# First feature blocks on rows without their token scale, in an eight-core hybrid retention and differential-attention step

## The chip, the cores and the metric

One Trainium2 chip, eight cores, one program on all of them. The metric is device time in microseconds of the slowest core. TensorE is called PE, VectorE DVE, ScalarE ACT, GpSimd POOL and SyncE SP, as in the profile.

## What is computed

One layer of a streaming encoder on 1024 prompt rows and 32 sample rows of width 1024. Cut to what matters for the change:

```python
def rms_norm(x, g):                     # float32
    y = x * lax.rsqrt(jnp.mean(x * x, axis=-1, keepdims=True) + EPS)
    return y * g

h = rms_norm(x, lp['g_mix'])
z = h @ lp['w_in']
rq, rk, rv, rg, dq, dk, dv, ga, gb = jnp.split(z, SPLIT_IDX, axis=-1)
rq = rope(rq, pos); rk = rope(rk, pos) * RET_DK ** -0.5
# retention on rq, rk, rv; differential attention on normed and rotated dq, dk and dv;
# both branches gated, projected, added to x; then a ConvFFN and a per-layer embedding gate
```

The token scale `rsqrt(mean(x*x) + EPS)` is one number for each row, so it can be applied to the rows of x or, as well, to the rows of a product x @ w. The gains `g_mix` belong to columns of x and have to be in before the product.

## The kernel before

**Split.** Each core owns 128 prompt rows (tile OWN) and 34 sample rows (tile ET); together they are the 162 columns of `xo` (features on the partitions). The seven other prompt tiles ("past" tiles, `xt`) are needed for keys alone, and each core projects all of them.

**Two ways of projecting.** For own rows `blocks` (L624) multiplies one group of weights (rk, rq, dk0, dq0, dk1, dq1, four blocks m of 128 columns each, eight k) with `ho`, the normed own rows, in float32; the result is feature-major in two PSUM banks, `features_out` (L986, ACT) copies it to `fm`, and `rows_of` (L642) turns it to token rows. For past tiles `project` (L652) takes three products of split numbers: `w_hi` (weights times `g_mix`, rounded to fp32r by ACT, `key_high` L1081), `w_lo` (the rest, DVE, `key_low` L1357), `xs_hi` (rows rounded by ACT, `tile_high` L1095) and `xs_lo` (the rest, POOL, `tile_low` L474). Each tile comes in two halves of four k, through a ring of three buffers. The past rows go in without their token scale: `scaled` (L1007, ACT) applies it where the product is copied out of PSUM to `z`.

**The start.** SP issues `xo` (L388), then the four blocks of the rk weights (L395), then past tiles 0 and 1 (L400). POOL issues the first part of the constants, 29 KB with `g_mix` (L472). PE runs 12 products of ones (WARM_UP, L606), sums the squares of the own rows (L609 to L611, bank 7), and runs 12 more. ACT takes the root (L985), DVE the reciprocal (L1349) and makes `ho` in eight steps (L1350), each with gain and scale in it. Then PE starts `blocks(0)` on rk.

**The order.** The work is written out by hand. PE follows STEPS: blocks rk, past tiles 0 to 3 (items 0 to 3), blocks rq, own keys (4), tile 4 (5), ET keys (6), tiles 5 and 6 (7, 8), own queries (9), blocks dk0, ET queries (10), blocks dq0, and on. ACT, DVE and POOL walk the same list. After item 1 PE sums the squares of tiles 0 to 2 and of the own rows as columns (`token_squares`, L615); ACT and DVE turn these into `inv` (`token_roots`, `token_scales`); `scaled(0)` waits for them. Then each item of rk goes ACT `scaled`, DVE rotation (L1446 to L1452, `rope_done`), and DVE squares of a later tile (`summed_squares`, L1367) between the items. `blocks(f)` waits for `fm_ev`, so that the banks of the group before have been copied out; in ACT's list `features_out(2)` stands behind `scaled(8)`, `scaled(9)`, a copy and half of `key_high(2)`.

## Time and profile before

| | us |
|---|---|
| runs before: median (lowest, highest) of 3 | 668.18 (649.36, 668.51) |
| the profiled execution | 649.14 |
| its span, core 3, the slowest | 647.4 |
| spans of the eight cores | 644.2 to 647.4 |
| PE busy | 637.8 (99%) |
| DVE, ACT, POOL busy | 337.9, 231.8, 104.3 |

The profile is of one execution on its slowest core. The time of an execution is its span and 1.74 us around it. Stretches below are microseconds from the span's start.

### The profile page before, as it was taken

Reading aid. Unit: us, or ns where it says so; the run is one execution under the profiler, and the core shown is the slowest. Engines: PE = TensorE matmul, PEld = TensorE weight load, DVE = VectorE, ACT = ScalarE, POOL = GpSimd, SP = SyncE. Lnnn points to the kernel's source line nnn. Section 1 sums busy time; section 2 is a strip of 40 time slices with the busy share of each in tenths; the row PEclk is TensorE's granted clock in tenths of the full one; section 3 lists DMA queues with packets and bytes.
Section 4 is the critical chain, followed back from the end, with each engine's and each line's share of the span. In section 5 each row is a group of like instructions: output and inputs, shape, how many; then the busy total and the mean of one; then the engine's idle time right before and its main releaser. Section 6 shows DMA issues by size and latency. Waiting matters only on the chain.

```text
span 647.4 us, 11034 instructions; the slowest of 8 cores (644.2 to 647.4 us)
## 1 busy us (share of the span) xinstructions
PE 637.8 (99%) x4454; PEld 583.6 (90%) x4454; DVE 337.9 (52%) x671; ACT 231.8 (36%) x607; POOL 104.3 (16%) x155
## 2 busy tenths in 40 slices
PE   7999999999999999999999999999999999999997
PEld 7888998898889888987878899999999999999997
DVE  4878858866997220167878731203312455653103
ACT  1753446565675431124352545301000332331012
POOL 0567303513540001120000000000000100000100
PEclk9999999999999999999999999999999999999999
DMA  8736203411646005633354400033688788777892
GB/s 228 220 132 193 67 4 113 136 33 33 175 138 227 2 1 180 227 133 143 131 185 141 168 29 1 1 109 132 236 281 295 269 284 284 278 255 247 284 304 115
DMA packets 19442, 103.81 MB, mean 160 GB/s; under 512 B 2242, under 2 KB 2786, under 8 KB 12096
## 3 DMA queue, kind: packets, MB, share of 16 engines
q1 hardware_dynamic: 17856, 96.39, 45.4%
q0 software_dynamic: 1536, 6.73, 2.9%
q8 instruction: 35, 0.57, 0.4%
q14 instruction: 15, 0.12, 0.1%
HBM read 100.19 MB, written 2.92 MB: 159 GB/s over the span
## 4 chain that ended last, share of the span: by engine, by line
PE 95%; DMA 3%; DVE 2%; issue 0%; ACT 0%; DVEq 0%; POOLq 0%
PE ps L583 91%; PE ps L686 2%; DMA cst<-in_cst 2%; DMA wbuf<-in_w 1%; PE ps L648 1%; PE ps L822 1%; PE ps L828 0%; DVE e_e L1566 0%; DVE e_own L1566 0%; DVE x_lo L1539 0%; DVE inv_b L1349 0%; ACT x_hi L1226 0%; DVE xr L1665 0%; DVE e_e L1565 0%; DVE e_own L1565 0%
## 5 line engine op out<-in xcount | busy, mean ns | idle before, releaser
L583 PE MATMUL ps<-ho,wbuf 128*128 128x136 f32 (+1 forms) x1024 | 131.1, 287 | 0.7 <-DVE ho L1351 0.7
L583 PEld LDWEIGHTS ps<-ho,wbuf 128*128 128x128 f32 x1024 | 127.2, 189 | 1.3 <-issue 1.1
L583 PE MATMUL ps<-xn,wbuf 128*128 128x136 f32 x832 | 97.0, 279 | 0.0
L583 PEld LDWEIGHTS ps<-xn,wbuf 128*128 128x128 f32 x832 | 96.7, 190 | 0.0
L481 POOL TENSOR_TENSOR xs_lo<-xt,xs_hi 128x512 fp32r<-128x512 f32 x42 | 66.3, 1590 | 108.4 <-ACT xs_hi L1109 108.4
L583 PE MATMUL ps<-w_hi,xs_hi 128*128 128x512 f32 x168 | 68.0, 405 | 0.0
L583 PE MATMUL ps<-w_hi,xs_lo 128*128 128x512 f32 x168 | 66.0, 393 | 0.0
L583 PE MATMUL ps<-w_lo_dk,xs_hi 128*128 128x512 f32 x112 | 44.3, 395 | 0.0
L583 PE MATMUL ps<-hid,wbuf 128*128 128x136 f32 x352 | 40.9, 279 | 0.0
L583 PEld LDWEIGHTS ps<-hid,wbuf 128*128 128x128 f32 x352 | 40.8, 190 | 0.0
L583 PEld LDWEIGHTS ps<-w_hi,xs_lo 128*128 128x128 f32 x168 | 31.6, 188 | 7.5
L583 PE MATMUL ps<-a_t,x_hi 128*128 128x272 f32 (+1 forms) x128 | 38.1, 298 | 0.0
L583 PEld LDWEIGHTS ps<-w_hi,xs_hi 128*128 128x128 f32 x168 | 31.6, 188 | 6.9
L583 PE MATMUL ps<-a_t,x_lo 128*128 128x272 f32 (+1 forms) x128 | 36.7, 287 | 0.0
L583 PE MATMUL ps<-a_low,x_hi 128*128 128x272 f32 (+1 forms) x128 | 36.7, 287 | 0.0
L1308 ACT ACTIVATE cv<-u,cst 128x134 f32<-128x134 f32 x44 | 19.5, 491 | 46.2 <-DVE u L1630 46.2
L1109 ACT ACTIVATE xs_hi<-xt 128x512 fp32r<-128x512 f32 x42 | 25.5, 629 | 16.0 <-PE ps L583 16.0
L583 PE MATMUL ps<-k_t,q_t 128*128 128x512 f32 (+1 forms) x80 | 30.4, 526 | 0.0
L1024 ACT ACTIVATE sq_z<-ps,st 128x128 f32<-128x128 f32 x56 | 19.8, 366 | 28.9 <-PE ps L583 28.9
L583 PEld LDWEIGHTS ps<-k_t,q_t 128*128 128x128 f32 x80 | 14.5, 189 | 15.7 <-issue 15.4
L1638 DVE SCALAR_TENSOR_TENSOR cv<-u,cst,cv 128x134 f32<-128x134 f32 x88 | 27.3, 350 | 0.8
L1626 DVE TENSOR_TENSOR u<-ps,inv_b 128x272 f32<-128x272 f32 x22 | 9.7, 442 | 30.9 <-PE ps L583 30.9
(254 smaller groups left out, 1083.0 us busy)
## 6 DMA issues: line engine op xcount, KB each, us to landing
wbuf<-in_w SPq DMA_DIRECT2D x55, 1024.0 KB, 5.2
wbuf<-in_w SPq DMA_DIRECT2D x32, 512.0 KB, 5.0
wbuf<-in_w SPq DMA_DIRECT2D x16, 704.0 KB, 5.6
xt<-in_x_past SPq DMA_DIRECT2D x7, 512.0 KB, 7.6
x_rows<-in_x_rows SPq DMA_DIRECT2D x7, 512.0 KB, 4.0
cst<-in_cst POOLq DMA_DIRECT2D x1, 2023.5 KB, 10.1
x_rows<-in_x_rows SPq DMA_DIRECT2D x1, 1024.0 KB, 6.0
cst<-in_cst SPq DMA_DIRECT2D x1, 768.0 KB, 5.9
```

The source lines that it names most:

```text
L481: pool.tensor_tensor(lo[:, :, :], xt[:, tile, half * HALF:(half + 1) * HALF, :], hi[:, :, :].bitcast(F32), ALU.subtract).then_inc(S["xsl_d ...
L583: return pe.matmul(out, lhs, rhs, start=start, stop=stop)
L648: last = pe.transpose(ps[0:r, bank, m * P:(m + 1) * P], fm[:, f % 2, m, tile_cols(tile)], ident)
L686: last = pe.transpose(ps[:, 3 + j % 2, m * P:m * P + r], src[0:r, m * P:(m + 1) * P], ident[0:r, 0:r])
L822: pe.transpose(out[:, E:QW], e_own[:, map_slot(h, 0), (b + 1) * P:(b + 2) * P], ident)
L1024: last = act.activation(sq_z[0:r, cut], src[:, cut], ACT.Square, scale=token_scale, accum_out=st[0:r, 64 + 4 * (j % 2) + m:65 + 4 * (j % 2 ...
L1109: act.activation(x_ring[j % X_RING][0][:, :, :], xt[:, tile, half * HALF:(half + 1) * HALF, :], ACT.Copy).then_inc(S["xsh_done"], 1)
L1308: act.activation(cv[:, g % 3, half, 2:Q], u[:, g % 3, half, 2:Q], ACT.Identity, bias=col("conv_b", j), scale=col("conv_w", 4 * FT + j)).th ...
L1626: dve.tensor_tensor(u[:, g % 3, :, :], pair_bank(5 + g % 3), bc(inv_b[:, 0, 0:Q], 2), ALU.mult).then_inc(S["u_cp"], 1)
L1638: last = dve.scalar_tensor_tensor(v, u[:, g % 3, half, tap:Q - 2 + tap], col("conv_w", tap * 2 * FT + 2 * g + half), v, ALU.mult, ALU.add)
```

## The change

1. SP issues the first constants ahead of `xo`; POOL no longer does.
2. As soon as `xo` and `g_mix` are there, ACT (k 0 to 3) and DVE (k 4 to 7) make `ho` as rows times gain, without the token scale. `blocks(0)` (rk) waits for these.
3. The two runs of warm-up products become one; the sum of the own squares goes behind `blocks(0)` on PE (`own_squares`), the root behind `features_out(0)` on ACT (`own_root`).
4. DVE multiplies `ho` by the scale (`own_normed`: a reciprocal and one product over all eight k) after the rotation of item 1. `blocks(1)` waits for it. The own and ET keys of rk get their scale in `scaled`.
5. The rk weights are split for the past tiles in two pairs of blocks (`first_key_high`, `first_key_low`, 128x256 each), the first pair when blocks 0 and 1 have landed; ACT's order is first pair, first half tile, second pair, second half tile.

```diff
         @block.sync
+            sp.dma_start(cst[:, 0:CST_PARTS[0]], t["cst"][:, 0:CST_PARTS[0]]).then_inc(c_in[0], 16)
             sp.dma_start(xo[:, :, :], t["x_e"]).then_inc(S["x_own_in"], 16)
         @block.gpsimd
-            load_small(0)
         @block.tensor
-            for _ in range(WARM_UP):
+            for _ in range(2 * WARM_UP):
                 mm(ps[:, 0, 0:P], ones[:, :], ones[:, :], True, True)
-            pe.wait_ge(S["sqo_done"], 1)
-            for k in range(KT // 2):
-                last = mm(ps[:, 7, 0:QW], ones[:, :], sq_half[:, k, :], k == 0, k == KT // 2 - 1)
-            last.then_inc(S["ssq_b_done"], 1)
-            for _ in range(WARM_UP):
-                mm(ps[:, 0, 0:P], ones[:, :], ones[:, :], True, True)
+            def own_squares():
+                pe.wait_ge(S["sqo_done"], 1)
+                for k in range(KT // 2):
+                    last = mm(ps[:, 7, 0:QW], ones[:, :], sq_half[:, k, :], k == 0, k == KT // 2 - 1)
+                last.then_inc(S["ssq_b_done"], 1)
             def token_squares(batch):
+                if not batch:
+                    pe.wait_ge(S["rt_own"], 1)
             def blocks(f, name):
+                if f == 1:
+                    pe.wait_ge(S["ho_done"], 1)
                         if f == 0 and m == 0:
-                            pe.wait_ge(S["ho_done"], k + 1)
+                            pe.wait_ge(S["gx_act" if k < HALF else "gx_dve"], k % HALF + 1)
             def project(n):
-                        pe.wait_ge(S["wl_done"], KT * (g // 2) + k + 1)
+                        if g:
+                            pe.wait_ge(S["wl_done"], KT * (g // 2 - 1) + k + 1)
+                        else:
+                            pe.wait_ge(S["wl_first"], KT + k + 1)
                     blocks(n, STREAM[n][0])
                     if n == 0:
+                        own_squares()
         @block.scalar
+            act.wait_ge(c_in[0], 16)
             act.wait_ge(S["x_own_in"], 16)
+            for k in range(HALF):
+                act.activation(ho[:, k, :], xo[:, k, :], ACT.Copy, scale=col("g_mix", k)).then_inc(S["gx_act"], 1)
             act.activation(sq_own[:, 0:HALF, :], xo[:, 0:HALF, :], ACT.Square).then_inc(S["sqo_act"], 1)
-            act.wait_ge(S["ssq_b_done"], 1)
-            act.activation(inv_b[:, 0, :], ps[:, 7, 0:QW], ACT.Sqrt, ...).then_inc(S["rt_own"], 1)
+            def own_root():
+                act.wait_ge(S["ssq_b_done"], 1)
+                act.activation(inv_b[:, 0, :], ps[:, 7, 0:QW], ACT.Sqrt, ...).then_inc(S["rt_own"], 1)
-                token_scale = inv[:, tile:tile + 1] if tile < OWN else 1.0
+                token_scale = inv[0:r, tile:tile + 1] if tile < OWN or g == 0 else 1.0
+            def first_key_high(j):
+                w, ms = blocks_of("rk"), slice(2 * j, 2 * j + 2)
+                act.wait_ge(block_in["rk"][2 * j], 16)
+                act.wait_ge(block_in["rk"][2 * j + 1], 16)
+                for k in range(KT):
+                    act.activation(four(w_hi, k)[:, ms, :], w[:, k, ms, :], ACT.Copy, scale=col("g_mix", k)).then_inc(S["wh_first"], 1)
-            key_high(0, range(HALF))
+            first_key_high(0)
             tile_high(0)
+            first_key_high(1)
             tile_high(1)
-            key_high(0, range(HALF, KT))
             past_squares(0)
             features_out(0)
+            own_root()
             tile_high(2)
         @block.vector
+            dve.wait_ge(c_in[0], 16)
+            for k in range(HALF, KT):
+                dve.tensor_scalar(ho[:, k, :], xo[:, k, :], col("g_mix", k), None, ALU.mult).then_inc(S["gx_dve"], 1)
-            dve.wait_ge(S["rt_own"], 1)
-            e(dve.reciprocal(inv_b[:, 0, :], inv_b[:, 0, :]))
-            for k in range(KT):
-                dve.scalar_tensor_tensor(ho[:, k, :], xo[:, k, :], col("g_mix", k), inv_b[:, 0, :], ALU.mult, ALU.mult
-                                         ).then_inc(S["ho_done"], 1)
+            def own_normed():
+                dve.wait_ge(S["rt_own"], 1)
+                e(dve.reciprocal(inv_b[:, 0, :], inv_b[:, 0, :]))
+                dve.wait_ge(S["fm_done"], 2)
+                dve.tensor_tensor(ho[:, :, :], ho[:, :, :], bc(inv_b[:, 0, :], KT), ALU.mult).then_inc(S["ho_done"], 1)
+            def first_key_low(j):
+                w, ms = blocks_of("rk"), slice(2 * j, 2 * j + 2)
+                for k in range(KT):
+                    dve.wait_ge(S["wh_first"], KT * j + k + 1)
+                    dve.scalar_tensor_tensor(four(w_lo["rk"], k)[:, ms, :], w[:, k, ms, :], col("g_mix", k),
+                                             four(w_hi, k)[:, ms, :].bitcast(F32), ALU.mult, ALU.subtract).then_inc(S["wl_first"], 1)
-            key_low(0)
+            first_key_low(0)
+            first_key_low(1)
...
                     dve.tensor_tensor(d4[:, :, 1, :], d4[:, :, 1, :], r4[:, :, 1, :], ALU.add).then_inc(S["rope_done"], 1)
+                if n == 1:
+                    own_normed()
                 if n < NB - EARLY:
                     summed_squares(EARLY + n)
```

SP's waits for slots that rk leaves, and its wait for `ho_done` ahead of rv1, follow the new counters.

## Rows read from the trace of the kernel before

**Rows 1.** Chain of waits, 0 to 40 us: start, duration, what held it
```profile
1.29 10.18 DMA cst<-in_cst
...
13.37 26.79 PE ps L583 x146
```

**Rows 2.** Windows: busy time (count) of PE, PEld, DVE, ACT, POOL; clock, DMA share, GB/s
```profile
13.37:60.00 46.63, 46.63 (x270) 41.23 (x271) 37.67 (x67) 25.45 (x54) 27.20 (x33) 1.00 0.58 188
```

**Rows 3.** SP issues, timeline: start, duration, queue, line
```profile
0.75 0.37 SPq L388 DMA_DIRECT2D xo<-in_x_e  x1
1.17 0.42 SPq L395 DMA_DIRECT2D wbuf<-in_w  x1
...
5.12 1.48 SPq L400 DMA_DIRECT2D xt<-in_x_past  x1
```

**Rows 4.** Issues to landing: count, KB, median us (these of Rows 3, and POOL's)
```profile
xo<-in_x_e SPq DMA_DIRECT2D x1, 648.0 KB, 6.1
wbuf<-in_w SPq DMA_DIRECT2D x1, 512.0 KB, 9.2
cst<-in_cst POOLq DMA_DIRECT2D x1, 29.0 KB, 10.2
...
xt<-in_x_past SPq DMA_DIRECT2D x1, 512.0 KB, 11.8
```

**Rows 5.** PE, timeline, 0 to 24 us
```profile
1.68 5.23 PE L583 MATMUL ps<-ones 128*128 128x128 f32 x24 [1.68 <-DVE ones L1334]
8.63 1.37 PE L583 MATMUL ps<-sq_half,ones 128*128 128x162 f32 x8 [1.72 <-DVE sq_half L1342]
9.84 2.84 PE L583 MATMUL ps<-ones 128*128 128x128 f32 x24
13.37 9.16 PE L583 MATMUL ps<-ho,wbuf 128*128 128x162 f32 x64 [0.69 <-DVE ho L1351]
...
22.50 0.48 PE L583 MATMUL ps<-w_hi,xs_hi 128*128 128x512 f32 x1
```

**Rows 6.** ACT, timeline: first weights, first half tiles
```profile
15.81 2.56 ACT L1093 ACTIVATE w_hi<-wbuf,cst 128x512 fp32r<-128x512 f32 x4 [5.38 <-DMA wbuf<-in_w]
18.28 1.14 ACT L1109 ACTIVATE xs_hi<-xt 128x512 fp32r<-128x512 f32 x2
```

**Rows 7.** DVE, timeline: own rows; squares of tiles 3 and 4
```profile
6.87 0.83 DVE L1340 TENSOR_TENSOR sq_own<-xo 128x648 f32<-128x648 f32 x1 [5.13 <-DMA xo<-in_x_e]
11.64 1.16 DVE L1349 RECIPROCAL inv_b<-inv_b 128x162 f32<-128x162 f32 x1
...
41.33 0.42 DVE L1372 TENSOR_TENSOR sq_ring<-sq_ring 128x256 f32<-128x256 f32 x1
...
44.07 0.68 DVE L1371 TENSOR_TENSOR sq_ring<-sq_ring 128x512 f32<-128x512 f32 x1
44.78 1.41 DVE L1372 TENSOR_TENSOR sq_ring<-sq_ring 128x256 f32<-128x256 f32 x1
```

**Rows 8.** POOL, timeline: half tiles before and after item 1
```profile
18.98 3.15 POOL L481 TENSOR_TENSOR xs_lo<-xt,xs_hi 128x512 fp32r<-128x512 f32 x2 [16.98 <-ACT xs_hi L1109]
...
44.06 1.85 POOL L481 TENSOR_TENSOR xs_lo<-xt,xs_hi 128x512 fp32r<-128x512 f32 x1 [3.99 <-ACT xs_hi L1109]
```

**Rows 9.** PE, timeline: starts of blocks rq and of blocks dq0
```profile
46.17 7.66 PE L583 MATMUL ps<-ho,wbuf 128*128 128x136 f32 x64
...
82.57 0.70 PE L583 MATMUL ps<-ho,wbuf 128*128 128x136 f32 x4
```

**Rows 10.** Waits of ACT and DVE, 37.5 to 82.5 us: total, times, longest
```profile
ACT z L1033 <- issue: 18.4, 4, 7.1
...
DVE rot L1446 <- ACT z L1033: 6.3, 5, 1.3
```

**Rows 11.** ACT, timeline: item 8, and the copy ahead of blocks dq0
```profile
77.85 1.14 ACT L1033 ACTIVATE z<-ps,st 128x128 f32<-128x128 f32 x4 [3.09 <-issue]
...
81.96 0.79 ACT L992 ACTIVATE fm<-ps 128x324 f32<-128x324 f32 x2
```

More of the change, by code:

```diff
@@ L333, in bc @@
             return v.unsqueeze(1).broadcast_to([v.shape[0], n, v.shape[1]])
-        names = """x_own_in sqx_done ones_done fm_zero xsh_done xsl_done wh_done wl_done half_done dh_done dl_done xph_done xpl_done al_done xh_done xl_done sqo_act lam_cp f_acc p_acc sg_in ssq_done ssq_b_done lam_prod rt_tok rt_own inv_done xg_done ho_done lam_sum lam_exp lam_done
+        names = """x_own_in sqx_done ones_done fm_zero xsh_done xsl_done wh_first wl_first wh_done wl_done half_done dh_done dl_done xph_done xpl_done al_done xh_done xl_done sqo_act lam_cp f_acc p_acc sg_in ssq_done ssq_b_done lam_prod rt_tok rt_own inv_done gx_act gx_dve ho_done lam_sum lam_exp lam_done
             proj z_done zn_done tables_done z_free sq_done rt_done rope_done tr_done tr_ev gate_ev sqo_done fm_done fm_ev gated og_done sqt_done
@@ L359, in used_up @@
             if before in (1, 3):
-                return [(S["fm_done"], 2 * before), (S["wl_done"], KT * (before + 1) // 2)]
+                return [(S["fm_done"], 2 * before), (S["wl_first"], 2 * KT) if before == 1 else (S["wl_done"], KT)]
             if before <= len(GROUPS):
@@ L449, in _ @@
                 if name == "rv1":
-                    sp.wait_ge(S["ho_done"], KT)
+                    sp.wait_ge(S["ho_done"], 1)
                     sp.wait_ge(S["rope_done"], LAST_PAST)
@@ L980, in _ @@
             act.activation(st[:, 60:61], ones[:, 0:1], ACT.Sqrt)
+            act.wait_ge(c_in[0], 16)
             act.wait_ge(S["x_own_in"], 16)
+            for k in range(HALF):
+                act.activation(ho[:, k, :], xo[:, k, :], ACT.Copy, scale=col("g_mix", k)).then_inc(S["gx_act"], 1)
             act.activation(sq_own[:, 0:HALF, :], xo[:, 0:HALF, :], ACT.Square).then_inc(S["sqo_act"], 1)
-            act.wait_ge(S["ssq_b_done"], 1)
-            act.activation(inv_b[:, 0, :], ps[:, 7, 0:QW], ACT.Sqrt, bias=eps[:, :], scale=1.0 / D).then_inc(S["rt_own"], 1)
+            def own_root():
+                act.wait_ge(S["ssq_b_done"], 1)
+                act.activation(inv_b[:, 0, :], ps[:, 7, 0:QW], ACT.Sqrt, bias=eps[:, :], scale=1.0 / D).then_inc(S["rt_own"], 1)
             def features_out(f):
@@ L1079, in past_squares @@
                 act.activation(sq_ring[:, b % SQ_RING, :, :], xt[:, b, :, :], ACT.Square).then_inc(S["sqx_done"], 1)
-            def key_high(g, ks):
-                if g == 0:
-                    for landing in block_in["rk"]:
-                        act.wait_ge(landing, 16)
-                    act.wait_ge(c_in[0], 16)
-                else:
-                    _, first, _, _, _, landings = UNITS[GROUPS[g]]
-                    act.wait_ge(w_landed[first], 16 * landings)
-                    act.wait_ge(S["proj"], ITEMS_OF[g - 2][-1] + 1)
+            def first_key_high(j):
[4 more added lines that the diff above has]
+                    act.activation(four(w_hi, k)[:, ms, :], w[:, k, ms, :], ACT.Copy, scale=col("g_mix", k)).then_inc(S["wh_first"], 1)
+            def key_high(g, ks):
+                _, first, _, _, _, landings = UNITS[GROUPS[g]]
+                act.wait_ge(w_landed[first], 16 * landings)
+                act.wait_ge(S["proj"], ITEMS_OF[g - 2][-1] + 1)
                 w = blocks_of(GROUPS[g])
@@ L1342, in _ @@
             dve.tensor_tensor(sq_half[:, :, :], sq_own[:, 0:HALF, :], own_sq, ALU.add).then_inc(S["sqo_done"], 1)
[L1344 removed]
             dve.tensor_scalar(c("g_dn"), c("g_dn"), 1.0 - LAM_INIT, None, ALU.mult)
             dve.tensor_tensor(lam_part[:, 0:2], c("lam")[:, 0:2], c("lam")[:, 2:4], ALU.mult).then_inc(S["lam_prod"], 1)
[L1348 to L1352 removed]
+            def own_normed():
[3 more added lines that the diff above has]
+                dve.tensor_tensor(ho[:, :, :], ho[:, :, :], bc(inv_b[:, 0, :], KT), ALU.mult).then_inc(S["ho_done"], 1)
+            dve.wait_ge(S["sqo_done"], 1)
             e(dve.tensor_tensor(sq_own[:, 0:2, :], sq_half[:, 0:2, :], sq_half[:, 2:4, :], ALU.add))
             dve.tensor_tensor(sq_t[:, 0:QW], sq_own[:, 0, :], sq_own[:, 1, :], ALU.add).then_inc(S["sqt_done"], 1)
+            def first_key_low(j):
[4 more added lines that the diff above has]
+                                             four(w_hi, k)[:, ms, :].bitcast(F32), ALU.mult, ALU.subtract).then_inc(S["wl_first"], 1)
             def key_low(g):
                 w = blocks_of(GROUPS[g])
[L1360 to L1361 removed]
+                dve.wait_ge(S["fm_done"], 2 * g + 2)
                 for k in range(KT):
[L1363 removed]
+                    dve.wait_ge(S["wh_done"], KT * (g // 2 - 1) + k + 1)
                     dve.scalar_tensor_tensor(four(w_lo[GROUPS[g]], k), w[:, k, :, :], col("g_mix", k),
```

4 lines of the change are left out of this document (removed).

## The prediction, made before the changed kernel was run

> **What bounds the kernel now.** I read the chain of waits first. It holds two pieces that matter here: the first constants, 10.18 us in flight, and from 13.37 us on PE without a break [rows 1]. The busy time by stretch says the same: between 13.37 and 60 us PE is busy for all of the 46.63 us, at a granted clock of 1.00, the higher of its two levels (2.4 GHz) [rows 2]. So the program is a start of 13.37 us and then a PE that never waits. A change at the start can win at most what it takes off these 13.37 us, 2.1% of the span, and only what stays won until PE would have to wait elsewhere.
>
> What ends last at the start is the constants: issued at 1.29 us on POOL's queue and landed 10.2 us later, at 11.5, with the reciprocal (1.16 us) and the first step of `ho` behind them [rows 4, 7]. The rows `xo` are there at 0.75 + 6.1 = 6.85 us, the first rk block at 1.17 + 9.2 = 10.37, past tile 0 at 5.12 + 11.8 = 16.92 [rows 3, 4]. ACT's first weight copy starts at 15.81 as the last rk block lands [rows 6]. Once constants and root are off the way, the first rk block is late next.
>
> **The start of PE.** The constants now go ahead of `xo` on SP. Their bytes were in the engines before rk's second block anyway, so rk's first block moves by nothing to one issue (0.37 to 0.42 us, [rows 3]); I take 0.2 and land it at 10.57. Gain without scale: four steps on ACT and four on DVE, behind `xo` at about 7.1 us. Eight steps with a scale in them take under 0.4 us each on DVE (PE's first product starts 0.57 us after the reciprocal's end at 12.80 with one of them between, [rows 5, 7]), so even at that price they end by 8.7, under the cover of the landing. The warm-up products in one run: the first 24 end at 6.91, the next 24 at 2.84 us, as they ran from 9.84 [rows 5]: 9.75, also covered. So `blocks(0)` starts at about 10.65 instead of 13.37: 2.72 us. Its other blocks don't hold it: each takes 9.0 / 4 = 2.25 us, and the landings of blocks 0 to 3 are (15.8 − 10.4) / 3 = 1.8 us apart on average.
>
> The sum of the own squares moves from idle time to PE's path behind these blocks: from 8.63 to the next product at 9.84 it is 1.21 us [rows 5]. Left of the gain: 2.72 − 1.21 = **1.5 us**. Its bounds: 1.2 if rk lands a whole issue later and 0.1 more is lost at a block, 1.8 if it lands no later.
>
> **Tile 0, its weights and rows.** `project(0)` would start at 22.50 − 1.5 = 21.0. ACT does the first pair of blocks (eight 128x256 copies) when block 1 has landed, at about 12.8. A 128x512 copy takes 2.56 / 4 = 0.64 us [rows 6]; half-width ones are between 0.32 and 0.64, and I take 0.37, near half: 3.0 us, to 15.8. Then the first half tile, held by past tile 0 at 17.1, 0.6 us; the second pair from 17.7 to 20.7; the second half tile to 21.3. POOL makes the low half in 3.15 / 2 = 1.58 us [rows 8]: 19.3 and 22.9. PE wants these at 21.0 and, 12 products on, at 23.8. DVE follows ACT's second pair one copy behind, held by POOL for up to 1.6 us, while PE needs a k only every 0.7 us. Nothing here is late; if the copies cost 0.64, the second half tile is ready at 25.8 and PE loses 2.0 us. SP's next issues wait for the first half tile and come 1.1 us earlier. The root behind `features_out(0)` is 0.4 us on ACT before a half tile with over 1 us to spare. Items 0 to 2 and the token squares then run 1.5 us earlier than before.
>
> **The scale of the own rows.** This is the bill. `own_normed` stands on DVE behind the rotation of item 1, which ended at 44.07 [rows 7] and now ends at 42.57. Behind it wait the squares of tile 4, the rotation of item 2 and all that follows. The reciprocal is 1.16 us and a gap. The product of 128x1296 with two SBUF inputs is not in the trace: 128x648 took 0.83 and 128x512 0.68 [rows 7], so 1.1 ns an element, 0.83 + 648 x 1.1 ns = 1.54 us. Bounds: 1.2 if it ran at half the price, 2.6 if POOL holds it up once. Together 2.74 us, so `ho` is whole at 45.3 at the earliest.
>
> POOL does hold DVE up. The 128x256 sum is 0.42 us alone (at 41.33), but 1.41 at 44.78, while POOL worked from 44.06 to 45.91; it ended 0.28 us behind POOL's end [rows 7, 8]. POOL's half tile now starts at about 42.6 and ends at 44.2 to 44.4; the product, ready at 43.8, runs to 45.7 or so. The sum that paid this 1.0 us before no longer does. So the added time on DVE is 2.74 + 0.6 − 1.0 = 2.3 us with the stall handed over, 2.74 without, 3.8 if one more stall falls in. I take **2.4**.
>
> The Trainium skill ("SBUF — State Buffer", section "SBUF: two separate sides") says that a DVE operation with two SBUF inputs and a GpSimd operation that reads SBUF share a port pair as an exclusive lock, which whoever starts first keeps for its whole instruction. The trace agrees at 44.78. By that rule the product could also hold POOL for its own 1.5 us; by a mere slowdown it would stretch by some tenths and POOL with it. With the rule the sum is +0.8 to +0.9, without it 2.74 − 1.5 = +1.2.
>
> **What waits for it.** First PE: it would be at `blocks(1)` at 46.17 − 1.5 = 44.67 [rows 9] and waits for `ho` until 45.75, some 1.1 us. That alone leaves 0.4 us of the gain. Second, a chain that the chain of waits doesn't show, since PE just covers it. From item 0's rotation on, DVE waits five times and each time for ACT's copy, 6.3 us in all, and ACT's four longest waits, 18.4 us, are laid to "issue", where the code has it wait for `inv_done` from DVE [rows 10]. So DVE and ACT hand each other the work from tile to tile with no gap until `scaled(8)` starts at 77.85; behind it stand ACT's two copies, half of `key_high(2)`, and `features_out(2)` at 81.96, whose first half ends near 82.36 [rows 11]. `blocks(3)` needs that and starts at 82.57 [rows 9]: a spare of 0.1 to 0.2 us. The chain begins 1.5 us earlier, with PE's token squares, and becomes 2.4 us longer; ACT's scale on own and ET keys adds nothing that I can see. So `blocks(3)` starts 2.4 − 1.5 = **0.9 us later** than before, less at most 0.2. After it ACT waits for PE again, and PE runs on as before.
>
> Sum: 649.14 + 0.9 = 650.0 us, against the profiled execution. Of the runs shown, the lowest (649.36) is like it; two stand at 668.2 and 668.5, so the median is 2.9% above the profiled execution. The forecast is for an execution like the profiled one. Own range of this case: 648.7 to 652.1, from the scale at 1.8 us and the start at 1.8 to the scale at 3.8 and the start at 1.2, with 0.4 us of a run's own spread at each end.
>
> **Rivals.**
> The gain stays. For it: PE has no wait at all from 13.37 to 60 [rows 2], and stalls of DVE may fall in its 6.3 us of waiting. Against it: the spare at `blocks(3)`. With DVE's chain no later than PE, only the wait at `blocks(1)` counts, or not even that: 649.14 − 1.5 to 649.14 − 0.4, about 648.1. Chance 0.2.
>
> The start doesn't move as far. For it: the constants in front of `xo`, with small rows, could cost more than an issue, and their 10.2 us in flight [rows 4] are unexplained; if rk lands only as late as PE now starts, less what `own_squares` takes, the start gives nothing. Against it: 29 KB beside 648. Then 649.14 + 2.4 = 651.5, or 652.7 with the squares on the path as well. Chance 0.17.
>
> PE falls to its lower pace. The change makes PE wait at `blocks(1)` and `blocks(3)`, some 1.1 us each. The first 24 products, after PE had stood idle, took 5.23 us, the second 24 took 2.84, 1.84 times less [rows 5]. If each wait cost what the start cost, that is 2 x 2.39 us: 649.14 + 0.9 + 4.8 = 654.8, slower than before; if the lower pace held for over 15.5 us of work, 0.84 of that passes 13 us and the time 663. It decides once a wait is longer than those that did no harm: 1.72 us behind 6.91 and 0.69 behind 12.68 were followed by the fast pace [rows 5]. Chance 0.04, half of it beyond 13 us.
>
> The forecast itself has 0.54, what I have not seen 0.05, on either side.
>
> **How the numbers follow.** 650.0 is the likeliest case. The low end, 646.5, is the first rival with 1 us of spread. The high end takes in the second and third rival and the two runs at 668, since nothing in the profile says in which group a median of the changed kernel's runs falls: 668.5 + 0.9 and rounded, 670. No case gets past 2% faster (636), as the whole start is 13.37 us; 2% (13 us) is about what a measurement of this kernel can tell from no change. Faster 0.01, same 0.96, slower 0.03 (the long form of the third rival and a share of the unseen).
>
> **What would show it.** Right: first product of `blocks(0)` near 10.6 us, `project(0)` near 21.0, `own_normed`'s product of 1.4 to 2.6 us, a wait of PE for DVE's `ho` of about 1.1 us near 44.7, and `blocks(3)` near 83.4 with a wait for ACT's `fm`; from there the old order at a fixed distance. Wrong: a PE without waits between 10.6 and 90 us (first rival), a first product after 12 us (second), products on `ho` 0.2 us apart after a wait (third), a wait of PE in tile 0 for `w_lo` or `xs_lo`.

## The result, and the profile after

Changed kernel: 668.38 us median of 4 runs (668.05 to 669.14). Kernel before, beside it: 658.77 (647.83 to 668.51). Ratio 1.0306, 95% interval 1.0275 to 1.0338: slower; 650.0 and "same" had been forecast. The ratio sets the changed kernel's executions, all near 668, against only those of the kernel before that stayed near 648 (649.36 and 647.83); of the plain medians it is 1.015. In every execution of the changed kernel the mean granted clock of six or all eight cores was near 0.954; the profiled one shows it as 0.81 for some 160 us. Run again on two chips where most executions stayed at 1.00 on all cores, the changed kernel took 649.9 and 650.5 us, 1.0036 (1.0022 to 1.0049) and 1.0030 (1.0018 to 1.0041) times the kernel before. So there are two effects, some 18 us of clock and some 2 us of the change, and the profiled execution shows both: cores 0 and 1 had the full clock (spans 646.2 and 647.9 us), cores 2 to 7 had not (665.4 to 666.3). Windows of core 3, columns as in [rows 2], with the granted clock third from the end:

```profile
10.00:16.00 6.00, 6.00 (x45) 6.00 (x44) 3.38 (x9) 4.33 (x11) 0.31 (x1) 0.98 0.92 311
16.00:20.00 4.00, 4.00 (x27) 4.00 (x25) 3.96 (x8) 4.00 (x10) 1.56 (x2) 0.81 0.82 272
20.00:100.00 80.00, 80.00 (x413) 71.80 (x412) 57.36 (x104) 34.57 (x81) 34.77 (x43) 0.81 0.35 108
100.00:170.00 70.00, 70.00 (x349) 61.53 (x348) 45.80 (x67) 36.24 (x135) 20.02 (x15) 0.81 0.21 66
170.00:185.00 15.00, 15.00 (x71) 12.30 (x70) 9.10 (x15) 8.43 (x35) 7.11 (x4) 0.92 0.31 87
185.00:640.00 455.00, 454.04 (x3327) 419.89 (x3326) 209.62 (x447) 139.22 (x337) 36.50 (x86) 1.00 0.53 175
```

The clock goes down at about 16 us and comes back within 170:185. PE is busy without a gap in the stretches around the fall; it waited for nothing, not even ahead of its first blocks (core 3, PE, timeline):

```profile
9.07 9.66 PE L583 MATMUL ps<-ho,wbuf 128*128 128x162 f32 x64
```

At 0.81 it does 413 instructions in 20:100, where core 1 does 453 although that core also waits. Behind 185 us both cores are at 1.00.

For the change itself core 1 is read (647.9 us; before, the same core had 644.5). PE, timeline, as in [rows 5, 9] (a group cut by the end of the view shows fewer products: `blocks(1)` and `blocks(3)` have 64 each):

```profile
10.61 9.10 PE L583 MATMUL ps<-ho,wbuf 128*128 128x162 f32 x64 [1.13 <-DMA wbuf<-in_w]
19.55 1.26 PE L583 MATMUL ps<-sq_half,ones 128*128 128x162 f32 x8
20.65 0.28 PE L583 MATMUL ps<-st,ones 128*128 128x2 f32 x2
...
45.16 7.65 PE L583 MATMUL ps<-ho,wbuf 128*128 128x136 f32 x64 [0.56 <-issue]
...
83.55 2.67 PE L583 MATMUL ps<-ho,wbuf 128*128 128x136 f32 x21 [1.18 <-ACT fm L1004]
```

The same places of core 1 before the change:

```profile
11.03 9.00 PE L583 MATMUL ps<-ho,wbuf 128*128 128x162 f32 x64
19.87 0.28 PE L583 MATMUL ps<-st,ones 128*128 128x2 f32 x2
...
43.67 6.50 PE L583 MATMUL ps<-ho,wbuf 128*128 128x136 f32 x54
...
80.10 6.15 PE L583 MATMUL ps<-ho,wbuf 128*128 128x136 f32 x51
```

The blocks begin 0.42 us earlier, and the own squares behind them make the token squares that open `project(0)` 0.78 later (19.87 to 20.65). At `blocks(1)` PE, now waiting, is 1.49 behind, at `blocks(3)` 3.45: the 3.4 us of the span. The waits of PE from 0 to 100 us behind its first instruction, where core 1 before had 0.2 us for `sq_half` and no other. The one laid to "issue" is that of `blocks(1)`, which by the code waits for `ho_done`; the product that sets it ended at 45.06:

```profile
PE ps L583 <- ACT fm L1004: 1.2, 1, 1.2
PE ps L583 <- DMA wbuf<-in_w: 1.1, 1, 1.1
PE ps L583 <- issue: 0.6, 1, 0.6
PE ps L583 <- ACT z L1045: 0.5, 1, 0.5
```

The chain of waits of the changed kernel, core 1, which answers [rows 1], no longer goes through PE up to 83 us; it comes from ACT's item 8, and that, by the code, from the token scale that DVE made:

```profile
75.74 3.10 issue
78.84 0.13 ACT z L1045
...
83.08 0.34 ACT fm L1004
83.42 0.14 issue
83.55 13.22 PE ps L583 x88
```

Here "issue" is ACT waiting for `inv_done`, as in [rows 10]; DVE's last step of that scale ended at 78.75. DVE, timeline, core 1 after the change; these answer to [rows 7]:

```profile
42.02 0.42 DVE L1479 TENSOR_TENSOR dkp<-dkp,rot 128x256 f32<-128x256 f32 x1
42.36 1.16 DVE L1368 RECIPROCAL inv_b<-inv_b 128x162 f32<-128x162 f32 x1
43.55 1.51 DVE L1370 TENSOR_TENSOR ho<-ho,inv_b 128x1296 f32<-128x1296 f32 x1
44.98 0.94 DVE L1397 TENSOR_TENSOR sq_ring<-sq_ring 128x512 f32<-128x512 f32 x1
...
53.55 0.15 DVE L1408 RECIPROCAL st<-st 128x1 f32<-128x1 f32 x1
```

And core 1 before:

```profile
41.24 0.42 DVE L1452 TENSOR_TENSOR dkp<-dkp,rot 128x256 f32<-128x256 f32 x1
41.58 0.68 DVE L1371 TENSOR_TENSOR sq_ring<-sq_ring 128x512 f32<-128x512 f32 x1
...
50.77 0.15 DVE L1382 RECIPROCAL st<-st 128x1 f32<-128x1 f32 x1
```

Item 1's rotation ends 0.78 later, as PE does. The scale takes 42.36 to 44.98, 2.62 us. From there to the token scale (the reciprocal on `st`) it is 8.57 us instead of 9.19: 0.62 less of stalls by POOL. Token scale: 50.77 to 53.55, +2.78 = 0.78 + 2.62 − 0.62; and 0.67 more by `blocks(3)`.

One length on PE sums this up: from its first product of the token squares in `project(0)` (`st,ones`, 19.87 and 20.65 above) to the first of `blocks(3)`. Before it is 60.23 us on core 1, and 60.17 to 60.22 on five others, 60.76 on two that already waited for `fm`. After it is 62.90 on core 1; in a repeat at full clock (`again`) 62.89 to 62.92 on seven cores, and 63.32 on the eighth, whose product took 1.84 us in place of 1.51. So the length grows by 2.7 us where PE had no wait before, and by about 2.1 where it already waited. What varies more from core to core is the start:

| us, mean of 8 cores (range) | before, profiled | changed (`again`) |
|---|---|---|
| `blocks(0)` | 11.52 (10.85 to 13.37) | 9.89 (8.92 to 10.50) |
| token squares in `project(0)` | 20.40 (19.68 to 22.36) | 19.87 (18.86 to 20.54) |
| `blocks(3)` | 80.74 (79.85 to 82.57) | 82.83 (82.18 to 83.43) |

### The profile page after: what moved, and what is told of

Its sections match the earlier page's. It is cut to its first block, busy times and chain, and to the rows that moved or that the text cites. A ratio compares the mean times of both kernels' runs of the same rounds, so it can differ in the third digit from the quotient of the medians.

```text
span 666.3 us, 11053 instructions; the slowest of 8 cores (646.2 to 666.3 us)
## 1 busy us (share of the span) xinstructions
PE 658.1 (99%) x4454; PEld 604.2 (91%) x4454; DVE 339.8 (51%) x676; ACT 235.3 (35%) x619; POOL 100.9 (15%) x154
## 4 chain that ended last, share of the span: by engine, by line
PE 97%; DMA 1%; DVE 1%; ACT 0%; SPq 0%; issue 0%; DVEq 0%
PE ps L583 92%; PE ps L693 2%; DMA wbuf<-in_w 1%; PE ps L652 1%; PE ps L830 1%; PE ps L836 0%; DVE e_e L1595 0%; DVE e_own L1595 0%; DVE x_lo L1568 0%; ACT x_hi L1242 0%; DVE xr L1694 0%; DVE e_e L1594 0%; DVE e_own L1594 0%; DVE gates L1693 0%; DVE gates L1688 0%
## 5 line engine op out<-in xcount | busy, mean ns | idle before, releaser
L583 PE MATMUL ps<-ho,wbuf 128*128 128x136 f32 (+1 forms) x1024 | 139.8, 299 | 1.2 <-DMA wbuf<-in_w 1.2
L583 PEld LDWEIGHTS ps<-ho,wbuf 128*128 128x128 f32 x1024 | 135.8, 200 | 1.7 <-DMA wbuf<-in_w 1.4
L482 POOL TENSOR_TENSOR xs_lo<-xt,xs_hi 128x512 fp32r<-128x512 f32 x42 | 61.6, 1473 | 131.5 <-ACT xs_hi L1124 131.5
L583 PE MATMUL ps<-w_hi,xs_hi 128*128 128x512 f32 x168 | 72.8, 433 | 0.0
L583 PE MATMUL ps<-w_hi,xs_lo 128*128 128x512 f32 x168 | 70.8, 421 | 0.0
L583 PE MATMUL ps<-w_lo_dk,xs_hi 128*128 128x512 f32 x112 | 46.6, 416 | 0.0
L583 PEld LDWEIGHTS ps<-w_hi,xs_lo 128*128 128x128 f32 x168 | 35.2, 210 | 7.4
L583 PEld LDWEIGHTS ps<-w_hi,xs_hi 128*128 128x128 f32 x168 | 35.3, 210 | 6.8
L583 PEld LDWEIGHTS ps<-w_lo_dk,xs_hi 128*128 128x128 f32 x112 | 23.0, 206 | 4.3
```

The source lines that it names most:

```text
L482: pool.tensor_tensor(lo[:, :, :], xt[:, tile, half * HALF:(half + 1) * HALF, :], hi[:, :, :].bitcast(F32), ALU.subtract).then_inc(S["xsl_d ...
L583: return pe.matmul(out, lhs, rhs, start=start, stop=stop)
```

## The experiments

The changed kernel as it is, run again on three chips, for the size of its loss and for the clock:

> The changed kernel as it is. In its runs so far at least six of eight cores stood at a mean granted clock of 0.953 to 0.955 with spans near 666 us, the other cores at 1.000 with 646.2 to 647.9; where the clock is lowered it stands at 0.81 from about 16 to about 177 us. Theory A (the new start of PE, without a pause from 1.7 us on, makes the chip lower the clock): again nearly every execution between 667 and 670 us. Theory B (the lowered clock comes by chance, as in about half of the executions before): about half of the executions between 648 and 651 us.

> The changed kernel as it is, once more. Of its executions so far 6 of 6 in the first measurement had six to eight cores at a mean granted clock near 0.954 (666 us), and 8 of 8 in the repeat had all cores at 0.997 to 1.000 (649.4 to 651.9 us), while the kernel before had 2 of 4 and 3 of 13 far above its lowest. If the lowered clock belongs to the chip and the time of the measurement and not to the change: 649 to 652 us, or in some executions well above, in no larger a share than the kernel before. If it belongs to the change: a larger share than the kernel before on the same chip.

> The changed kernel as it is, a fourth measurement. Seen so far with a core below 0.99: 6 of 6, 0 of 8 and 2 of 13 executions of it, and 2 of 4 (by time), 3 of 13 and 3 of 25 of the kernel before. If the lowered clock of the first measurement belongs to that chip and hour: a median of 649.5 to 651 us and a ratio of 1.002 to 1.005 where no core is lowered. If it belongs to the change: again more than half of the executions at 666 us and above.

`again` and `again2`: 649.9 and 650.5 us, the ratios given above. `again3`: 668.67, ratio 1.031 (1.0289 to 1.033), all eight cores at a mean clock of 0.954 or 0.955 in the profiled execution; the kernel before had a median of 669.12 in that session (647.79 at the lowest). So on this chip, which often lowers the clock, the two kernels stood level as plain medians.

**The start.** Three edits of PE's start. With one run of warm-up products (`one_warmup`):

```diff
-            for _ in range(2 * WARM_UP):
+            for _ in range(WARM_UP):
```

> The changed kernel with 12 warm-up products in place of 24, so that PE pauses from about 6.9 us until the first rk block lands at 8.6 to 10.4 us. Theory A in the form that the unbroken warm-up counts: most executions back at 648 to 651 us. Theory A in the form that the early dense work from 9 us on counts: 667 to 670 us, as the changed kernel. Theory B: half and half.

With PE's old order in the changed kernel (`old_start`):

```diff
-            for _ in range(2 * WARM_UP):
+            for _ in range(WARM_UP):
...
+            own_squares()
+            for _ in range(WARM_UP):
+                mm(ps[:, 0, 0:P], ones[:, :], ones[:, :], True, True)
...
                     if n == 0:
-                        own_squares()
```

> The changed kernel with PE's start put back: 12 products, the squares of the own rows when they are ready (about 9.3 us), 12 more, and then the rk blocks, at about 13.3 us; all other parts of the change stay. Theory A: executions at or near 650 us in as many cases as the kernel before has, and by the sum of the prediction 649.1 + 2.4 (scale on the chain of DVE) = 651.5 us there. Theory B: half and half, the same 651.5.

And the kernel before with its two warm-ups joined (`before_merged`):

```diff
-            for _ in range(WARM_UP):
+            for _ in range(2 * WARM_UP):
...
-            for _ in range(WARM_UP):
-                mm(ps[:, 0, 0:P], ones[:, :], ones[:, :], True, True)
```

> The kernel before with its two runs of 12 warm-up products joined into one, nothing else changed: PE works from 1.7 to 8.8 us, sums the squares to 10 us and then pauses until 13.4 us. If the unbroken warm-up is what counts: most executions at 667 to 670 us. If the early start of the real products counts, or chance: as the kernel before, 648 to 651 us in about half of the executions or more.

No execution beside these had a pair of cores near 0.954, so what the three expect of the clock was not told; they show the start. Measured in one session: `one_warmup` 652.76, ratio 1.0071 (1.0058 to 1.0084); `old_start` 655.22, 1.0112 (1.0096 to 1.0128); `before_merged` 650.98, 1.0044 (1.0030 to 1.0058), beside 1.0036 for the changed kernel. PE, timeline, slowest core of `old_start`:

```profile
10.27 2.53 PE L583 MATMUL ps<-sq_half,ones 128*128 128x162 f32 x8 [3.51 <-DVE sq_half L1364]
12.59 4.68 PE L583 MATMUL ps<-ones 128*128 128x128 f32 x24
17.11 5.13 PE L583 MATMUL ps<-ho,wbuf 128*128 128x162 f32 x36
```

of `one_warmup`:

```profile
11.19 11.04 PE L583 MATMUL ps<-ho,wbuf 128*128 128x162 f32 x61 [4.62 <-DMA wbuf<-in_w]
```

and of `before_merged`:

```profile
13.12 9.09 PE L583 MATMUL ps<-ho,wbuf 128*128 128x162 f32 x52 [2.20 <-DVE ho L1349]
```

On these cores the pause of PE is followed by slow products: eight squares take 2.53 us instead of 1.26, 24 warm-up products 4.68 instead of 2.84 [rows 5], and 61 products of the blocks 11.04 us, 181 ns each against 9.00 / 64 = 141. It is so on all cores of `one_warmup` (pauses of 2.02 to 4.62 us) and `old_start` (2.68 to 4.42), and on six of `before_merged`; on its other two the same pause of 2.20 was followed by 9.16 us for the blocks. Behind the changed kernel's own pauses, up to 1.46 us, the blocks take 9.10. So without the longer warm-up, or with the squares ahead of the blocks, the changed kernel loses more; neither edit is what makes it lose at full clock. In all three the length to `blocks(3)` is what its kernel has elsewhere: 62.89 in `one_warmup`, 62.87 in `old_start`, 60.75 in `before_merged` (which waits 0.5 us for `fm`).

**The weights and the constants.** The first weights split as before the change (`no_pairs`; the waits for them follow), and the constants back on POOL's queue (`cst_pool`):

```diff
-            first_key_high(0)
+            key_high(0, range(HALF))
             tile_high(0)
-            first_key_high(1)
             tile_high(1)
+            key_high(0, range(HALF, KT))
...
-            first_key_low(0)
-            first_key_low(1)
+            key_low(0)
```

> The changed kernel with the first weights split as before, all four blocks at once in two halves of four k. Theory C: project of item 0 waits for these no longer than for the first low half of the rows, and the chain hangs on the token squares: within 0.5 us of the changed kernel, 649.4 to 650.4 us. Rival E (the pairs are what makes project early): later by the time between the landing of block 1 and of block 3, about 1.5 to 3 us, 651.5 to 653 us.

```diff
         @block.sync
-            sp.dma_start(cst[:, 0:CST_PARTS[0]], t["cst"][:, 0:CST_PARTS[0]]).then_inc(c_in[0], 16)
         @block.gpsimd
+            load_small(0)
```

> The changed kernel with the first constants issued by POOL again. In the kernel before seven of the eight cores began the rk blocks at 10.9 to 11.8 us and only the slowest, core 3, at 13.4; in the changed kernel they begin at 8.9 to 10.5 us. Theory C: the gain steps on ACT and DVE wait for the constants as before, PE begins the blocks 1 to 2 us later, the chain of DVE follows one for one: 651 to 652 us, with a wider spread between cores. If the queue of the constants doesn't matter: 649.5 to 650.3 us.

`no_pairs` 652.49, ratio 1.0049 (1.0033 to 1.0065), where `again2` in the same session has 1.0030: a microsecond or nothing, as the intervals overlap; its length to `blocks(3)` is 63.25 to 63.34 on four cores, some 0.35 more, and 62.89 to 62.97 on the other four, no more than the changed kernel's. `cst_pool` 652.48, 1.0039 (1.0023 to 1.0054): seven cores ran as in the changed kernel (646.7 to 648.5), one waited for its constants, 651.0. That core, PE, timeline:

```profile
10.98 10.81 PE L583 MATMUL ps<-ho,wbuf 128*128 128x162 f32 x64 [1.98 <-ACT ho L992]
21.63 1.26 PE L583 MATMUL ps<-sq_half,ones 128*128 128x162 f32 x8
```

So late constants on POOL's queue were an accident of single cores in both profiles (here the wait for them ends at 10.4 us, after 9.1 in flight), and the new queue takes away that accident, and little on the other seven.

**The scale.** The same product once more, in place (`scale_twice`; the own rows of all blocks behind the first carry their scale twice, so that outputs differ), and the scale moved ahead of the first token scale, where DVE stands idle (`scale_early`):

```diff
                 dve.wait_ge(S["fm_done"], 2)
+                e(dve.tensor_tensor(ho[:, :, :], ho[:, :, :], bc(inv_b[:, 0, :], KT), ALU.mult))
                 dve.tensor_tensor(ho[:, :, :], ho[:, :, :], bc(inv_b[:, 0, :], KT), ALU.mult).then_inc(S["ho_done"], 1)
```

> The changed kernel with the product of the scale done a second time on DVE (so the own rows carry the scale twice from the second group on, and the outputs differ). Theory C (the chain DVE to ACT up to the third group sets when PE goes on, so that work on it counts in full): later by the product's 1.43 to 1.5 us, 651.7 to 652.3 us, or up to 1 us more or less as POOL's half tiles stop another operation; PE's wait ahead of blocks dq0 grows from 1.2 to about 1.5 us and the one ahead of blocks rq from 0.6 to about 2. Rival D (the loss lies in the start): less than 0.5 us.

```diff
             first_key_low(1)
...
+            own_normed()
...
-                if n == 1:
-                    own_normed()
```

> The changed kernel with the scale of the own rows (reciprocal and product, 2.6 us) moved on DVE from behind the rotation of item 1 to ahead of the first token scales, where DVE stands idle for 3.5 to 4 us waiting for ACT. Theory C (the 1.9 us that the change costs are the scale lying on the chain DVE to ACT to the third group of blocks, lengthened by about 2 us): that chain is as long as before, and the time falls by about 2 us against the changed kernel, to that of the kernel before within 0.5 us (about 647.5 to 648.3 us); PE's waits of 0.6, 0.5 and 1.2 us ahead of blocks rq, item 5 or 6 and blocks dq0 are gone. Rival D (the loss lies in the start, by the own squares on PE's path and the later landings): no change, 649.5 to 650.3 us.

`scale_twice` fell on the chip that often lowers the clock: 669.81, ratio 1.0331 (1.0301 to 1.0361). In the profiled execution six cores had no stretch at 0.81, and they answer. Core 2, DVE, timeline:

```profile
43.01 1.51 DVE L1370 TENSOR_TENSOR ho<-ho,inv_b 128x1296 f32<-128x1296 f32 x1
44.55 1.65 DVE L1371 TENSOR_TENSOR ho<-ho,inv_b 128x1296 f32<-128x1296 f32 x1
```

and PE, timeline, of the same core:

```profile
46.30 1.98 PE L583 MATMUL ps<-ho,wbuf 128*128 128x136 f32 x15 [2.27 <-issue]
...
84.66 2.55 PE L583 MATMUL ps<-ho,wbuf 128*128 128x136 f32 x20 [1.20 <-ACT fm L1004]
```

From the token squares at 20.10 to 84.66 it is 64.56 us, 1.64 more than the changed kernel's 62.92, for 1.65 us of added product. On cores 3 and 7 it is 64.48 and 64.52. So work put there is paid in full, or nearly. On cores 0, 1 and 6 the wait at `blocks(1)`, 2.25 to 2.34 us as on the others, was followed by slow products (9.32 us for the 64 instead of 7.65); PE came to `blocks(3)` after 64.06 to 64.18 us and no longer waited for `fm`.

`scale_early` took 649.87, ratio 1.0011 (1.0001 to 1.0021), against 1.0030 for the changed kernel in the same session: some 1.2 us of the loss came back, not 2. Only 0.3 of this lies in the length below; in the two profiled executions the slowest core also began its token squares 0.5 us earlier (20.40 and 20.93), with which the edit has nothing to do. The whole scale now lies in time that was idle, and yet the length to `blocks(3)` is 62.54 to 62.73 us on seven cores, 0.3 under the changed kernel's. On core 3 alone it is 60.31, that of the kernel before. What differs from core 3 is POOL. Core 7, DVE, timeline, with the scale and the rotation of item 0:

```profile
30.94 1.69 DVE L1370 TENSOR_TENSOR ho<-ho,inv_b 128x1296 f32<-128x1296 f32 x1
...
35.95 1.02 DVE L1474 TENSOR_TENSOR rot<-z,cst 128x256 f32<-128x256 f32 x1 [1.28 <-ACT z L1045]
36.89 1.52 DVE L1475 TENSOR_TENSOR rot<-z,cst 128x256 f32<-128x256 f32 x1
```

and POOL of the same core:

```profile
31.36 1.43 POOL L499 TENSOR_SCALAR cst<-cst 128x128 f32<-128x128 f32 x1
...
35.39 2.74 POOL L482 TENSOR_TENSOR xs_lo<-xt,xs_hi 128x512 fp32r<-128x512 f32 x2
```

On core 3, whose blocks took 10.77 us behind a pause of 1.84, the product lay between two half tiles, and POOL has

```profile
33.34 0.30 POOL L499 TENSOR_SCALAR cst<-cst 128x128 f32<-128x128 f32 x1
...
36.24 1.29 POOL L482 TENSOR_TENSOR xs_lo<-xt,xs_hi 128x512 fp32r<-128x512 f32 x1
```

and DVE two rotations of 0.42 us each at 37.58 and 37.92. On core 7 the product holds POOL's 0.3 us instruction for 1.43; POOL runs its half tiles beside the rotation of item 0, and DVE pays 1.02 + 1.52 for what takes 0.84. On six of the seven cores POOL's instruction took 1.43 to 1.48 us. On core 0 it went ahead in 0.30, as DVE's squares held the scale up and the product started at 31.82, and there the product held a later POOL instruction, which takes 0.46 us on core 7 (POOL, core 0):

```profile
31.97 1.68 POOL L510 TENSOR_TENSOR rope_k<-cst 128x128 f32<-128x128 f32 x1
```

So on all seven one POOL instruction took some 1.1 to 1.2 us more and both half tiles ran in one go (2.73 to 2.75 us), and on core 3 neither. The token scale is equally far from the token squares on cores 7 and 3 (33.52 − 20.40 and 35.50 − 22.38, both 13.12 us), and the end of item 1's rotation is 24.12 and 21.80 us from them: the whole 2.3 us arise in these two rotations. That POOL's lateness is the cause is read from one core against seven; no edit tested it.

**The clock.** What brings the 0.81? On the chip of `again3` and `scale_twice`, which often lowered it: the kernel before with only the constants moved to SP (`cst_alone`, the diff of `cst_pool` the other way round), and three kernels of above once more.

> The kernel before with one part of the change alone, the first constants issued by SP ahead of the own rows. If these constants set the start only on a core where they come late, as core 3 in the profile before (13.4 us against 10.9 to 11.8 on the others): the slowest core's first rk block at 11 to 12 us, and the time lower than the kernel before by 0 to 1 us, with a smaller spread. If the constants ahead of the rows make these late: higher by 0.3 to 0.5 us.

> The changed kernel with the first constants on POOL's queue again, for the clock. If the constants' place on SP is what makes the lowered clock more frequent: as often as the kernel before on this chip. If PE's early start is: as often as the changed kernel on a chip that lowers it at all (20 of 24 pairs of cores on the one). Where no core is lowered: 650 to 652.8 us, as measured before.

> The changed kernel with PE's old start and the constants on SP, for the clock. If PE's early start makes the lowered clock more frequent: as often as the kernel before. If the constants do: as often as the changed kernel. Where no core is lowered: about 655 us, as measured before, since PE then works its first products at the lower of its levels after a wait of 3.5 us.

> The changed kernel with the scale in DVE's idle time. Its first 30 us are those of the changed kernel, so by either theory the clock is lowered as often as there. Where no core is lowered: 649.3 to 650 us, 0.1% above the kernel before, as measured once.

`cst_alone` 672.66, ratio 1.0366 (1.0346 to 1.0387); `cst_pool2` 669.01, 1.0331 (1.0275 to 1.0388); `old_start2` 674.21, 1.0389 (1.0371 to 1.0407); `scale_early2` 668.88, 1.0306 (1.0281 to 1.0331). `cst_alone` missed its own expectation too: its blocks began at 11.9 to 16.2 us, not at 11 to 12, as on five cores PE paused for 2.1 to 3.1 us ahead of the own squares. Windows of its core 0:

```profile
10.00:14.00 4.00, 4.00 (x19) 4.00 (x18) 1.58 (x3) 0.40 (x1) 0.00 (x0) 0.50 0.99 302
14.00:18.00 4.00, 4.00 (x29) 4.00 (x28) 3.97 (x11) 3.37 (x6) 0.20 (x1) 0.81 0.55 207
18.00:22.00 4.00, 4.00 (x32) 4.00 (x31) 4.00 (x4) 3.97 (x7) 2.97 (x2) 1.00 0.41 142
22.00:26.00 4.00, 4.00 (x28) 3.96 (x27) 3.49 (x7) 0.42 (x2) 0.00 (x0) 0.88 0.97 239
26.00:100.00 74.00, 74.00 (x376) 66.20 (x375) 45.18 (x91) 33.01 (x77) 31.98 (x42) 0.81 0.35 112
```

Two things lie one behind the other. Behind a PE pause of 3.07 us the clock is 0.50, the lower of the two levels, through 10:14; it returns within 14:18, whose 0.81 is a mean. Then comes 1.00, and within 22:26 the long stretch at 0.81 begins, which is neither level. It takes cores in neighbouring pairs. Pairs of cores with a mean clock of 0.94 to 0.96, on that chip: the kernel before 19 of 92, the changed kernel 20 of 24, `scale_twice` 15 of 28, `cst_alone` 19 of 24, `cst_pool2` 20 of 32, `old_start2` 23 of 24, `scale_early2` 14 of 24. As the slowest core sets the time, one pair is enough: 14 of 23 executions of the kernel before had one, and all 39 of the others, too many for chance alone. No one part of the change is in all of these: `cst_alone` has nothing but the constants' queue, `cst_pool2` has all but that, `old_start2` has the old start of PE. On the chip of `again`: none of 32, and none of 52 of the kernel before; on that of `again2`: 1 of 52, 5 of 48 for `scale_early`, 5 of 32 for `cst_pool`, 2 of 24 for `no_pairs`, and none of 100 of the kernel before. Another lowering takes all four cores of one die and costs more: on the chip of `again` 3 of 13 executions of the kernel before took 731 to 757 us, with means of 0.814 to 0.889 on one die and 1.00 on the other, and on that of `again2` 3 of its 25 and 1 of 13 of the changed kernel were like it; no trace of one was kept.

Is the greater share due to the kernel, or to the place that a kernel under test has in the measurement? An unchanged copy of the kernel before was run in that place four times.

> The kernel before, unchanged, for a second profile of its start on eight cores. If core 3 of the first profile was the exception: seven or eight cores begin the rk blocks between 10.8 and 12 us and blocks dq0 between 79.8 and 81.5 us, and the time is 647.5 to 649.5 us. If the first profile was typical of the slowest core: again one core near 13.4 us and 82.6 us, and 649 us. If the clock is lowered here: its stretch at 0.81 begins when PE has worked on the rk blocks for some 6 us, as in the changed kernel, that is at 17 to 20 us.

> The kernel before, unchanged, in the place in which the other kernels were run. If the change (or any edit of the start) makes the lowered clock more frequent: on the chip that lowers it, 15 to 30% of the pairs of cores as for the kernel before beside it, and no difference between the two. If the place in the measurement does: 55 to 95% of the pairs, as for all others run there, and a median near 668.5 us. On a chip that doesn't lower it, neither is told, and both stand at 647.5 to 649 us.

> The kernel before, unchanged, in the place of the changed one. Ratio 1.000 wherever the granted clock stays at 1.00. Where pairs of cores are lowered to 0.81: if the lowering belongs to the changed kernels, this copy is lowered as seldom as the kernel before beside it (about 1 pair in 5), median of the undisturbed runs 648; if it belongs to the place in the measurement, it is lowered in nearly every run, 668, ratio 1.03.

> The kernel before, unchanged, once more in the place of the changed one, for a chip that lowers the clock. Ratio 1.000 at a granted clock of 1.00. On a chip that lowers: as seldom lowered as the kernel before beside it if the lowering belongs to the changed kernels (median of undisturbed runs 648), lowered in nearly every run, 668, ratio 1.03, if it belongs to the place in the measurement.

Ratios 1.0007 (0.9997 to 1.0016), 1.0009 (1.0000 to 1.0019), 0.9999 (0.9989 to 1.0010), 0.9995 (0.9987 to 1.0004). On their three chips hardly any pair had a mean of 0.94 to 0.96 (one, of the kernel before beside them). So the place makes no difference at full clock, within 0.2%; on the chip that often lowers it was not tried, and the cause of the higher share stays open.

## Why the prediction was wrong

**The class.** The step that failed is in the chances: the lowered clock was put at nothing. The forecast took the two runs of the kernel before at 668 into its upper end, with "nothing in the profile says in which group a median of the changed kernel's runs falls", and then gave slower 0.03 as though that group had no part in it. All four timed runs fell into it. The one slower case, PE at the lower pace after a wait, isn't what happened: on core 3 PE was at 0.81 with no wait at all ahead of it, while core 1 waited 1.13 us at the same place and stayed at 1.00. With two of the three runs shown 2.9% above the profiled execution, the chances had to carry both outcomes. Among the rivals the stretch at 0.81 was missing. The runs price it, 666 us a core against 648; they leave open why all four fell there and the kernel before only in two of four beside them. It decided the class, not the cost of the change: at full clock the same comparison gave 1.0036 and 1.0030, the "same" that was forecast. The Trainium skill ("TensorE: Matmul & The Clock Gate", section "Seeing it yourself") states a peak-current limit that takes a whole die to 13/16 of TensorE's clock and holds it while the load lasts. The figure agrees with the 0.81 measured. Extent and length do not, and there the measurement decides: in the profiled execution cores 0 and 1 kept 1.00 beside cores 2 and 3 of their die, and the clock came back within 170:185 with PE busy for all of the 15 us. The executions of 731 to 757 us above, with one die lowered and the other not, are of the stated extent.

**The gain of the start, "left of the gain 1.5 us".** This is the mis-sized term of the change proper. `blocks(0)` near 10.65 was right on core 1 (10.61) and late for `again` (8.92 to 10.50, mean 9.89); right within 0.1 was the price of the squares (19.55 to 20.65 is 1.10 us; 1.21 forecast). What was wrong is what it was taken from: 13.37 us is core 3's start [rows 5], whose constants landed 10.2 us after issue [rows 4], where the other seven cores had 7.1 to 7.9. They began `blocks(0)` at 10.85 to 11.82. In the mean over cores the token squares come 20.40 − 19.87 = 0.5 us earlier, and on core 1 0.8 later. The second rival had this outcome ("the start gives nothing") and 0.17, but by another way, a late rk; its sign, a first product after 12 us, didn't come.

**The scale, 2.4 taken.** Right in that DVE's chain carries it to `blocks(3)`, 0.3 low in size. Reciprocal 1.16 and product 1.51 (1.54 forecast), 2.62 together; the length to `blocks(3)` is 2.7 longer. The term that missed is the stall handed over: 0.62 came back before the token scale, and 0.67 was paid again between it and `blocks(3)`. The product wasn't held up to 45.7 by POOL either; it held POOL. POOL's first `rope_k` behind the half tile, core 1, timeline, after the change:

```profile
42.35 1.30 POOL L482 TENSOR_TENSOR xs_lo<-xt,xs_hi 128x512 fp32r<-128x512 f32 x1 [3.98 <-ACT xs_hi L1124]
43.61 1.76 POOL L510 TENSOR_TENSOR rope_k<-cst 128x128 f32<-128x128 f32 x1
```

It took 0.63 before. It started 0.06 us behind the product and ended at 45.37, 0.31 behind the product's end at 45.06. By the exclusive lock that the Trainium skill ("SBUF — State Buffer", section "SBUF: two separate sides") states, the later of the two waits for the whole of the earlier; the trace agrees, here with POOL as the one that waits.

**What waits for it.** `blocks(1)`: a wait of 0.6 us (1.1 forecast) near 45. `blocks(3)`: 1.2 us for `fm` at 83.55 (near 83.4 forecast); the spare was as small as taken, and two cores before had none. The chain from tile to tile that the chain of waits of before didn't show now shows its last stretch, from 73.81 to 83.55. Not forecast: 0 to 1.5 us for the first rk block at `blocks(0)`, and 0.5 us for ACT's `z`.

**The sum.** +0.9 was forecast. With the start at −0.5 and the length at +2.7 it is +2.2 at `blocks(3)` in the mean over cores; the table has 82.83 − 80.74 = 2.1, as two cores before already waited 0.5 us; the two repeats at full clock measured 1.9 and 1.5 us on the median. That they lie at 649.9 and 650.5 beside the forecast 650.0 is luck in part: the kernel before took 648.0 and 649.0 there, and the forecast started from 649.1.

**Tile 0.** Right: eight copies of 128x256 in 3.31 us on core 1 (3.0 forecast), and PE waits for nothing in tile 0. The pairs brought little that PE could use; without them the length is 0 to 0.4 us longer.

**The rivals.** "The gain stays" fell: PE waits at `blocks(3)` on all cores of `again`. "PE falls to its lower pace" has a real mechanism, at `blocks(1)` too once the wait is 2.3 us (`scale_twice`, three cores of six), but not at the changed kernel's waits: ahead of the start, pauses of 1.84 (core 3 of `scale_early`), 1.98, 2.20 us and more were followed by slow products, but for two cores at 2.20 in `before_merged`; 1.46 here and 1.78 in `no_pairs` were not.

No version here beat the kernel before. The nearest is `scale_early`, 1.0011. Its core 3 suggests what it lacks, a scale that doesn't make POOL late; that was not tried.

## What to carry to other kernels

A start read from the slowest core is read from that core's accident: take the landing times of all cores before pricing what a change removes from it. Work put into the "idle" time of an engine isn't free if it makes another engine late: in `scale_early` the scale lay in DVE's idle time and the length shrank by 0.3 us only. Look at what the neighbour does in that stretch, not at the idle time alone. Where runs of before fall into two groups, the chances of the verdict have to carry both.

## What the runs showed of the hardware

- A granted clock of 0.81, in one stretch of about 160 us, on neighbouring pairs of cores, beginning some 6 us after the first blocks (core 3: 9.07 us, and within 15:16) with no wait ahead of it; it cost 18 us of 648. On one chip it came often; on a second 13 of 156 pairs of the changed kernels and none of 100 of the kernel before had a mean of 0.94 to 0.96; on four more, two pairs in all.
- The product on 128x1296 that started 0.06 us ahead of a POOL instruction of 0.63 us made it last 1.76; one such push of 1.1 us on POOL goes with 2.3 us on DVE's chain over the next two tiles (24.12 against 21.80 us, cores 7 and 3 of one execution of `scale_early`).
- A pause of PE of 3.07 us (`cst_alone`, core 0) was followed by a granted clock of 0.50; eight products of the own squares took 2.53 us there, and 1.37 [rows 5] at full clock, behind a pause of 1.72.
